# Modulation blocks as unsplit fp32 products on four column tiles, with load buffers of their own

## The chip, the core and the metric

The kernel runs on one core of a Trainium2 chip. The core has a matrix engine (TensorE, PE in the profile, with its weight loads as PEld), a vector engine (VectorE, DVE), an activation engine (ScalarE, ACT), a general one (GpSimd, POOL) and a queue that mostly issues transfers (SyncE, SP). The metric is the device time of one execution in microseconds, as a median of several.

## The reference, cut to what matters

One inference step of a two-layer encoder, everything in fp32: 256 frames of a new stream and 16 frames of each of 8 running streams, 384 tokens of 2048 features. Layer 0 mixes tokens with stick-breaking attention, layer 1 with trailing means; a SwiGLU net (5632 wide) follows each. Before every sub-layer a norm is scaled and shifted, and behind it a gate is applied; these six vectors per layer come from the conditioning vectors c, nine in all (one of the new stream, eight of the running ones):

```python
def ada_modulation(c, w, b):
    mod = jax.nn.silu(c) @ w + b          # (9, 2048) @ (2048, 12288), for each layer
    return [m[:, None, :] for m in jnp.split(mod, N_MOD, axis=-1)]

def swiglu(h, w_gate, w_up, w_down):
    return (jax.nn.silu(h @ w_gate) * (h @ w_up)) @ w_down

def trunk(x, c, ...):
    for i in range(DEPTH):
        shift1, scale1, gate1, shift2, scale2, gate2 = ada_modulation(c, w_ada[i], b_ada[i])
        h = rms_norm(x, g_mix[i]) * (1.0 + scale1) + shift1
        ...                               # layer 0: qkv, attention, w_o; layer 1: pooling mixer
        x = x + gate1 * mix
        h = rms_norm(x, g_ffn[i]) * (1.0 + scale2) + shift2
        x = x + gate2 * swiglu(h, w_gate[i], w_up[i], w_down[i])
```

The weights w_ada take 201 MB, a third of all that is read.

## The kernel before, in words

All weights are read once, in pieces of 512 x 512 (1 MB), laid out as four k-tiles of 128 x 512. A piece lands in one of the four slots of the buffer raw. Four pieces make a column of 512 outputs (a modulation block, or a part of q, k, v, gate, up); a chunk of the feed-forward net is 12 pieces (4 gate, 4 up, 4 down), and there are 11 chunks per layer.

Dense products keep fp32 precision by splitting both sides in two: ACT rounds a piece into w_hi (hi, L512), DVE writes the rest into w_lo (lo, L898), and TensorE makes three products per tile, high by high, high by low, low by high (product, to_features, to_tokens). Each of w_hi and w_lo has four slots, used in the order of the pieces.

The 48 modulation blocks come in two kinds. The first 8 (scales and shifts of layer 0) stand alone at the start: they use the same w_hi and w_lo against 18 columns, c in two parts (ada_block, L1393 and L1394). The other 40 stand between dense pieces: 12 beside QKV, 4 beside the output projection w_o, 24 beside the 11 chunks of layer 0 and the first chunk of layer 1. There a modulation piece, called a sub, follows a dense piece in turn (load_pair, mixed). Its weights are cut into three bf16 parts: w_top by ACT (L519), w_mid and again w_top by DVE (L903, L905), in the same memory as w_hi and w_lo. TensorE multiplies the three parts of each k-tile with c32 (c in three bf16 parts, 32 columns): twelve products, each on one of four column tiles of 32 output rows (ada_sub, L1408), which accumulate in one bank. After four subs ACT takes the bank out (mod_out, L540 or L542), TensorE adds the parts up and turns the block with a small product (ada_turn, L1419 or L1421), and DVE adds the bias (mod_in, L924).

The order on each engine is written by hand; semaphores count the pieces (raw_loaded per slot, hi_ready, lo_ready, sub_used) and tie the engines together. SP loads a piece when lo_ready says that its slot of raw has been split. The norms are made in four quads of four k-tiles: squares on ACT, sums on DVE, a product with ones on TensorE (norm_stats), the root, then norm_apply, in which DVE and ACT prepare the quads; the list between says which weight pieces are split in the middle of that. In a chunk, gate_out applies Silu to the four gate tiles (L804), times_up multiplies by up, POOL and ACT split the result, and down_add adds a quarter of the output to the residual x. The three functions mixed_chunk (with modulation) and dense_chunk (without) run this for FFN0, once for FFN1, and for the ten last chunks.

Of the kernel before, what the change touches and what calls it, by code (L numbers as in the profile page):

```python
# [19 lines left out]
f32 = mybir.dt.float32  # L20
f32r = mybir.dt.float32r
# [30 lines left out]
W_ADA = 0  # L52
W_QKV = 8
W_O = W_QKV + 6 * HG
W_FFN0 = W_O + 8
W_POOL = W_FFN0 + 5 * CHUNKS
W_FFN1 = W_POOL + 1
W_REST1 = W_FFN1 + 5
W_END = W_REST1 + 3 * (CHUNKS - 1)

# [9 lines left out]
C18 = 2 * NC  # L70
# [32 lines left out]
def encoder_step(nc, x_prompt, x_sample, c_prompt, c_sample, cache_k, cache_v, state_pool,  # L103
# [5 lines left out]
    with ctx:  # L109
# [34 lines left out]
        c18, _ = nxt("c18", [P, KT * C18 + 48], f32r)  # L144
        c32, _ = nxt("c32", [P, KT, C32], bf16)
# [4 lines left out]
        fold, _ = nxt("fold", [C18, NC])  # L150
        mod18, MOD = nxt("mod18", [C18, 512])
        fold32, _ = nxt("fold32", [P, NC])
# [6 lines left out]

        mod128 = at(MOD, "mod128", [P, 512])  # L160
        w_top = at(R1, "w_top", [P, 4, 2, 4, 512], bf16)
        w_mid = at(R1 + 32768, "w_mid", [P, 4, 4, 512])
        c_rest = at(H0 + 42496, "c_rest", [P, 2, KT, NC])
# [38 lines left out]
        raw_loaded = [sem(f"raw_loaded{s}") for s in range(4)]  # L202
# [5 lines left out]
        cT_done, c18_ready, parT_done, par_ready = sem("cT_done"), sem("c18_ready"), sem("parT_done"), sem("par_ready")  # L208
        top_rest = sem("top_rest")
# [54 lines left out]
        def mid_top(s):  # L264

            return w_mid[:, s].bitcast(bf16).rearrange("p k (n two) -> p k n two", two=2)[:, :, :, 1]

        parG = par[:, 2 * MODT:]
        c_hi = c18[:, 0:KT * C18].rearrange("p (k c) -> p k c", c=C18)
# [7 lines left out]
        def unit(W, n):  # L277

            return W + n // 4, n % 4
# [14 lines left out]
        BETWEEN_1 = [[], [2], [3], []]  # L294
# [12 lines left out]
        def _(sp):  # L307
            def load(W, s, src, first=False):
                if not first:
                    sp.wait_ge(lo_ready, 4 * W + s - 3)  # L310
                sp.dma_start(raw[:, s], src).then_inc(raw_loaded[s], 16)

            def load_ada(W, layer, j, first=False):
                for s in range(4):
                    load(W, s, ada_src(layer, j, s), first)

            def load_cols(W, w, col):
                for s in range(4):
                    load(W, s, rows(w[s * 512:(s + 1) * 512, ds(col, 512)]))

            load_ada(0, 0, 0, first=True)
            with sp.Fori(1, 8) as j:
                load_ada(j, 0, j)
            def load_pair(W, j, dense, layer, a):

                for n, src in ((2 * j, dense), (2 * j + 1, ada_src(layer, a, j))):
                    load(*unit(W, n), src)

            for n in range(3 * HG):
                cols = slice(n // 3 * 512 + n % 3 * D, n // 3 * 512 + n % 3 * D + 512)  # L330
                for j in range(4):
                    load_pair(W_QKV + 2 * n, j, rows(w_qkv[0, j * 512:(j + 1) * 512, cols]), 0, ADA_QKV + n)

# [19 lines left out]
            for s in range(4):  # L353
                sp.wait_ge(lo_ready, 4 * (W_O - 1) + s + 1)
                load_cache(0, s)
            sp.wait_ge(sub_used, 4 * W_O)
# [18 lines left out]

            for s in range(4):
                sp.wait_ge(kv_used, 16 * HG - 3 + s)
                src = ada_src(0, ADA_O, s // 2) if s % 2 else o_rows(0, s // 2)
                sp.dma_start(raw[:, s], src).then_inc(raw_loaded[s], 16)
            for i in range(4):  # L380
                for j in range(4):
                    if i or j >= 2:
                        load_pair(W_O + 2 * i, j, o_rows(i, j), 0, ADA_O + i)

            def load_down(W, layer, c):
                for s in range(4):
                    load(W, s, rows(w_down[layer, ds(c * 512, 512), s * 512:(s + 1) * 512]))

            def load_mixed(W, layer, c, a):

                for i, w in enumerate((w_gate, w_up)):
                    for j in range(4):
                        load_pair(W + 2 * i, j, rows(w[layer, j * 512:(j + 1) * 512, ds(c * 512, 512)]), 1, a + i)
                load_down(W + 4, layer, c)

            with sp.Fori(0, CHUNKS) as c:
                load_mixed(W_FFN0 + c * 5, 0, c, c * 2 + (ADA_FFN - 24))
            for s in range(4):
                load(W_POOL, s, rows(w_pool[0, s]))
            for j in range(2):  # L400
                load_pair(W_FFN1, j, rows(w_gate[1, j * 512:(j + 1) * 512, 0:512]), 1, ADA_LAST - 24)
# [7 lines left out]
            for j in range(2, 4):  # L409
                load_pair(W_FFN1, j, rows(w_gate[1, j * 512:(j + 1) * 512, 0:512]), 1, ADA_LAST - 24)  # L410
            for j in range(4):
                load_pair(W_FFN1 + 2, j, rows(w_up[1, j * 512:(j + 1) * 512, 0:512]), 1, ADA_LAST - 23)
# [91 lines left out]
        def _(act):  # L504
            step = Tally(act_step)

            def hi(W, subs, first=False):
                for s in subs:
                    act.wait_ge(raw_loaded[s], 16 * W + 16)
                    if not first:  # L510
                        act.wait_ge(sub_used, 4 * W + s - 3)
# [1307 lines left out]
```

## Time and profile before

| what | value |
| --- | --- |
| median of 3 runs | 3685.31 us (3678.46 to 3687.81) |
| profiled execution | 3687.03 us, of which the span is 3685.2 us |
| granted TensorE clock, mean over the span | 0.963 of full speed |
| PE, PEld, DVE, ACT, POOL busy | 3422.9, 3105.0, 2372.4, 1523.9, 183.0 us |
| read from memory | 630.5 MB, 175 GB/s over the span |

The span is what the trace shows from the first to the last instruction. A line number names a line of the kernel; an arrow out<-in names the tile written and those read. Matmuls are pipelined: a record's length holds its way through the array, so the pace of TensorE is read from the distance of starts. "idle before" is time in which the engine stood still ahead of a group, with what ended it.

### The profile page before, as it was taken

The numbers are of one execution on the slowest core, as the hardware profiler recorded it, in microseconds if no ns is written. First come the engines' busy times: TensorE is split into PE (matmuls) and PEld (weight loads), VectorE is DVE, ScalarE is ACT, GpSimd is POOL, SyncE is SP. The second block draws the span as 40 slices with busy tenths as digits, with TensorE's granted clock in tenths as the row PEclk, the third lists the DMA queues.
The fourth block names the chain that finished last, engine by engine and source line by source line (L and its number), as shares of the span: only waits on it lengthen the run. The fifth ranks groups of instructions, "written<-read, shape, count | busy, mean of one in ns | idle before, by whom it ended". The sixth has DMA issues, their size and how long they took to land.

```text
span 3685.2 us, 48571 instructions
## 1 busy us (share of the span) xinstructions
PE 3422.9 (93%) x19811; PEld 3105.0 (84%) x19811; DVE 2372.4 (64%) x1955; ACT 1523.9 (41%) x1232; POOL 183.0 (5%) x171
## 2 busy tenths in 40 slices
PE   6699998887898999999999999955999999999998
PEld 3477776666687899999999999945999999999998
DVE  6888886677678776677677776788733334444443
ACT  5644443777744534344433334434322222222221
POOL 0000000111100000000000000010000000000000
PEclk8899999999999999999999999977999999999999
DMA  7776775565565555556555555511533333333331
GB/s 265 251 243 235 250 240 200 197 208 205 175 225 174 184 194 185 190 182 205 195 192 184 188 187 196 203 65 60 206 127 126 128 123 132 128 126 124 126 125 57
DMA packets 325249, 645.18 MB, mean 175 GB/s; under 512 B 11562, under 2 KB 14130, under 8 KB 324402
## 3 DMA queue, kind: packets, MB, share of 16 engines
q1 hardware_dynamic: 317984, 630.29, 50.2%
q10 hardware_dynamic: 7194, 13.91, 1.0%
q8 instruction: 49, 0.80, 0.1%
q14 instruction: 22, 0.17, 0.0%
HBM read 630.47 MB, written 13.69 MB: 175 GB/s over the span
## 4 chain that ended last, share of the span: by engine, by line
PE 86%; DVE 7%; ACT 3%; issue 2%; DMA 1%; SPq 0%; POOL 0%; ACTq 0%; DVEq 0%; POOLq 0%
PE bank L1380 22%; PE bank L1382 21%; PE bank L1381 21%; PE bank L1462 4%; PE bank L1464 4%; PE bank L1463 4%; PE bank L1408 3%; DMA raw<-in_w_ada 1%; DVE sq_sum L941 1%; DVE w_lo L898 1%; PE bank L1419 1%; PE bank L1582 1%; PE bank L1540 1%; PE bank L1583 1%; DVE s_lo L1121 0%
## 5 line engine op out<-in xcount | busy, mean ns | idle before, releaser
L898 DVE TENSOR_TENSOR w_lo<-raw,w_hi 128x2048 fp32r<-128x2048 f32 x364 | 832.1, 2290 | 910.5 <-ACT w_hi L512 910.5
L512 ACT ACTIVATE w_hi<-raw 128x2048 fp32r<-128x2048 f32 x364 | 694.1, 1914 | 1478.9 <-PE bank L1382 1213.0
L1380 PE MATMUL bank<-h_hi,w_hi 128*128 128x384 f32 x3136 | 1066.1, 340 | 52.2 <-DVE h_lo L969 33.8
L1382 PE MATMUL bank<-h_hi,w_lo 128*128 128x384 f32 x3136 | 1054.2, 336 | 0.0
L1381 PE MATMUL bank<-h_lo,w_hi 128*128 128x384 f32 x3136 | 1053.9, 336 | 0.0
L1380 PEld LDWEIGHTS bank<-h_hi,w_hi 128*128 128x128 f32 x3136 | 593.1, 189 | 98.4 <-issue 89.0
L1381 PEld LDWEIGHTS bank<-h_lo,w_hi 128*128 128x128 f32 x3136 | 593.4, 189 | 0.0
L1382 PEld LDWEIGHTS bank<-h_hi,w_lo 128*128 128x128 f32 x3136 | 593.0, 189 | 0.0
L1380 PE MATMUL bank<-act_hi,w_hi 128*128 128x384 f32 x1408 | 472.7, 336 | 0.0
L1381 PE MATMUL bank<-act_lo,w_hi 128*128 128x384 f32 x1408 | 470.4, 334 | 0.0
L1382 PE MATMUL bank<-act_hi,w_lo 128*128 128x384 f32 x1408 | 470.4, 334 | 0.0
L903 DVE TENSOR_TENSOR w_mid<-raw,w_top 128x2048 f32<-128x2048 f32 x160 | 365.5, 2285 | 8.3 <-ACT w_top L519 8.3
L905 DVE TENSOR_TENSOR w_top<-w_mid 128x2048 bf16<-128x2048 f32 x160 | 366.7, 2292 | 5.5
L519 ACT ACTIVATE w_top<-raw 128x2048 bf16<-128x2048 f32 x160 | 303.9, 1900 | 135.9 <-PE bank L1382 128.6
L1380 PEld LDWEIGHTS bank<-act_hi,w_hi 128*128 128x128 f32 x1408 | 264.3, 188 | 5.1 <-POOL act_lo L488 4.7
L1381 PEld LDWEIGHTS bank<-act_lo,w_hi 128*128 128x128 f32 x1408 | 264.3, 188 | 0.0
L1382 PEld LDWEIGHTS bank<-act_hi,w_lo 128*128 128x128 f32 x1408 | 264.3, 188 | 0.0
L1462 PE MATMUL bank<-w_hi,h_hi 128*128 128x512 f32 x576 | 231.1, 401 | 18.4 <-DVE h_lo L969 18.4
L1464 PE MATMUL bank<-w_hi,h_lo 128*128 128x512 f32 x576 | 225.6, 392 | 0.0
L1463 PE MATMUL bank<-w_lo,h_hi 128*128 128x512 f32 x576 | 225.0, 391 | 0.0
L488 POOL TENSOR_TENSOR act_lo<-act_f,act_hi 128x384 fp32r<-128x384 f32 x88 | 88.0, 1016 | 2407.1 <-ACT act_hi L799 2406.0
L1462 PEld LDWEIGHTS bank<-w_hi,h_hi 128*128 128x128 f32 x576 | 108.5, 188 | 60.0 <-issue 38.8
(199 smaller groups left out, 3131.0 us busy)
## 6 DMA issues: line engine op xcount, KB each, us to landing
raw<-in_w_ada SPq DMA_DIRECT2D x192, 1024.0 KB, 5.7
raw<-in_w_gate SPq DMA_DIRECT2D x88, 1024.0 KB, 5.1
raw<-in_w_up SPq DMA_DIRECT2D x88, 1024.0 KB, 5.1
raw<-in_w_down SPq DMA_DIRECT2D x88, 1024.0 KB, 5.1
raw<-in_w_qkv SPq DMA_DIRECT2D x48, 1024.0 KB, 5.2
raw<-in_cache_k SPq DMA_DIRECT2D x32, 1024.0 KB, 5.4
raw<-in_cache_v SPq DMA_DIRECT2D x32, 1024.0 KB, 5.3
raw<-in_w_o SPq DMA_DIRECT2D x16, 1024.0 KB, 5.1
```

The source lines that it names most:

```text
L512: act.activation(w_hi[:, s], raw[:, s], ACT.Copy).then_inc(hi_ready, 1)
L519: act.activation(w_top[:, s, 0], raw[:, s], ACT.Copy).then_inc(hi_ready, 1)
L898: dve.tensor_tensor(w_lo[:, s], raw[:, s], w_hi[:, s].bitcast(f32), ALU.subtract).then_inc(lo_ready, 1)
L903: dve.tensor_tensor(w_mid[:, s], raw[:, s], w_top[:, s, 0], ALU.subtract).then_inc(lo_ready, 1)
L905: dve.tensor_tensor(w_top[:, s, 1], w_mid[:, s], mid_top(s), ALU.subtract).then_inc(top_rest, 1)
L1380: pe.matmul(out, w, a, start=start, stop=False)
L1381: pe.matmul(out, w, al, start=False, stop=False)
L1382: return pe.matmul(out, wl, a, start=False, stop=stop)
L1408: last = pe.matmul(bank[q:q + C32, acc_bank, :], c32[:, kt], w, start=(i < 4), stop=(i >= 3 * KT - 4))
L1462: pe.matmul(out, h_hi[:, kt, cols], w_hi[:, s, k], start=(kt == 0), stop=False)
L1463: pe.matmul(out, h_hi[:, kt, cols], w_lo[:, s, k], start=False, stop=False)
L1464: last = pe.matmul(out, h_lo[:, kt, cols], w_hi[:, s, k], start=False, stop=(kt == KT - 1))
```

## The change

All 48 blocks are computed in one way. A modulation piece isn't split any more: TensorE reads it from raw as fp32, against c32, which now holds c itself in fp32 (9 of 32 columns, the rest zero). A sub has four products, one per k-tile, each on a column tile of its own; the four tiles are added up by ada_turn as before. The passes of w_top, w_mid and c_pieces are gone, and so are w_hi and w_lo for modulation weights.

The four slots of raw are shared out: slots 0 and 1 for dense pieces, slots 2 and 3 for modulation pieces (the first 8 blocks use all four). Modulation pieces have semaphores of their own (ada_loaded, ada_used). w_hi and w_lo hold four dense pieces at all times. At the start the norm's squares and sums are spread between the first three blocks, and the first four dense pieces are split after the last of the eight blocks. In a chunk, DVE splits the following chunk's piece after down_add, where the dense chunks had it ahead of that; one function chunk replaces mixed_chunk and dense_chunk on ACT and DVE.

```diff
-        c32, _ = nxt("c32", [P, KT, C32], bf16)
+        c32, _ = nxt("c32", [P, KT, C32])
...
-        w_top = at(R1, "w_top", [P, 4, 2, 4, 512], bf16)
-        w_mid = at(R1 + 32768, "w_mid", [P, 4, 4, 512])
...
-        raw_loaded = [sem(f"raw_loaded{s}") for s in range(4)]
+        raw_loaded = [sem(f"raw_loaded{s}") for s in range(2)]
+        ada_loaded, ada_used = [sem(f"ada_loaded{s}") for s in range(4)], sem("ada_used")
...
+        def ada_slot(j):
+
+            return 2 + j % 2
...
-        BETWEEN_1 = [[], [2], [3], []]
+        BETWEEN_1 = [[], [3], [], []]
...
+            def load(d, n, src):
+
+                sp.wait_ge(lo_ready, d + (n - 1))
+                sp.dma_start(raw[:, n % 2], src).then_inc(raw_loaded[n % 2], 16)
+
+            def load_ada(a, j, layer, col):
+
+                sp.wait_ge(ada_used, a * 4 + (j - 1))
+                src = rows(w_ada[layer, j * 512:(j + 1) * 512, ds(col, 512)])
+                sp.dma_start(raw[:, ada_slot(j)], src).then_inc(ada_loaded[ada_slot(j)], 16)
...
+            for d in range(2):
+                sp.wait_ge(ada_used, 29 + d)
+                sp.dma_start(raw[:, d], qkv_rows(d)).then_inc(raw_loaded[d], 16)
+            for d in range(D_O):
+                if d + 2 < D_O:
+                    load(0, d + 2, qkv_rows(d + 2))
+                load_ada(ADA_QKV + d // 4, d % 4, 0, 512 * (ADA_QKV + d // 4))
...
+            def hi(d, n):
+
+                s = n % 4
+                act.wait_ge(raw_loaded[n % 2], d * 8 + 16 * (n // 2 + 1))
+                act.wait_ge(sub_used, d + (n - 3))
+                act.activation(w_hi[:, s], raw[:, n % 2], ACT.Copy).then_inc(hi_ready, 1)
...
+            mod_out(1, 6)
+            norm_squares(0, range(2))
+            mod_out(2, 6)
+            norm_squares(0, range(2, 4))
+            norm_std(0)
+            with act.Fori(3, 8) as a:
+                mod_out(a, 6)
+            for j in range(4):
+                act.wait_ge(raw_loaded[j % 2], 16 * (j // 2 + 1))
+                act.activation(w_hi[:, j], raw[:, j % 2], ACT.Copy).then_inc(hi_ready, 1)
             norm_apply(0)
...
-            def mid(W, s):
-
-                dve.wait_ge(hi_ready, 4 * W + s + 1)
-                dve.tensor_tensor(w_mid[:, s], raw[:, s], w_top[:, s, 0], ALU.subtract).then_inc(lo_ready, 1)
-                dve.wait_ge(lo_ready, 4 * W + s + 1)
-                dve.tensor_tensor(w_top[:, s, 1], w_mid[:, s], mid_top(s), ALU.subtract).then_inc(top_rest, 1)
...
+            with loop(dve, 3, 8, {}) as a:
                 mod_in(a, 0, a, 7)
-                lo(a + 1, [3])
-            mixed(W_QKV, 0); mixed(W_QKV, 1); mixed(W_QKV, 2)
-            mod_in(7, 0, 7, 7)
-            mixed(W_QKV, 3)
+            for n in range(4):
+                lo(0, n)
             norm_coef(0)
             own()
-            dve.wait_ge(c18_ready, 4)
-            c_pieces()
             norm_apply(0)
...
+                lo(d, 11)
+                if a is not None:
+                    dve.wait_ge(ada_done, a + 2)
                 for s in range(4):
-                    down_add(4 * W + 17 + s, s, r, layer)
-                    following(W, 20 + s)
...
+                    down_add(d + (9 + s), s, r, layer)
                     if not last:
-                        dense(W, 12 + s)
-                    down_add(4 * W + 9 + s, s, r, 1)
...
+                        lo(d, 12 + s)
...
+            def ada_sub(a, j, acc_bank, early=False, first=False):
+
+                s = j if early else ada_slot(j)
+                if j == 0 and not first:
                     pe.wait_ge(mod_ready, a)
-                pe.wait_ge(top_rest, 4 * (a - ADA_QKV) + j + 1)
+                pe.wait_ge(ada_loaded[s], a * 16 + 16 if early else ada_count(a, j))
                 for k in range(4):
-                    kt = 4 * j + k
-                    for piece, w in enumerate((w_top[:, s, 0, k], mid_top(s)[:, k], w_top[:, s, 1, k])):
-                        i = 3 * kt + piece
-                        q = C32 * (i % 4)
-                        last = pe.matmul(bank[q:q + C32, acc_bank, :], c32[:, kt], w, start=(i < 4), stop=(i >= 3 * KT - 4))
-                last.then_inc(sub_used, 1)
...
+                    q = C32 * k
+                    last = pe.matmul(bank[q:q + C32, acc_bank, :], c32[:, 4 * j + k], raw[:, s, k], start=(j == 0), stop=(j == 3))
+                last.then_inc(ada_used, 1)
```

On TensorE, at the border of two pairs in the QKV stage, the sub stood like this before (w_top and w_mid are the bf16 parts, w_hi and w_lo the halves of the dense piece, c_62 is c32):

```order
L1464 MATMUL bank<-w_hi,h_lo 128x512
L1408 MATMUL bank<-w_top,c_62 32x512
L1408 MATMUL bank<-w_mid,c_62 32x512
L1408 MATMUL bank<-w_top,c_62 32x512 x2
L1408 MATMUL bank<-w_mid,c_62 32x512
L1408 MATMUL bank<-w_top,c_62 32x512 x2
L1408 MATMUL bank<-w_mid,c_62 32x512
L1408 MATMUL bank<-w_top,c_62 32x512 x2
L1408 MATMUL bank<-w_mid,c_62 32x512
L1408 MATMUL bank<-w_top,c_62 32x512
L1462 MATMUL bank<-w_hi,h_hi 128x512
```

The same place of the changed kernel (raw is the load buffer, c_61 is c32):

```order
L1379 MATMUL bank<-w_hi,h_hi 128x512
L1380 MATMUL bank<-w_lo,h_hi 128x512
L1381 MATMUL bank<-w_hi,h_lo 128x512
L1330 MATMUL bank<-raw,c_61 32x512 x4
L1379 MATMUL bank<-w_hi,h_hi 128x512
L1380 MATMUL bank<-w_lo,h_hi 128x512
```

Twelve products of the sub have become four, at the same place between the dense ones. On DVE, at the end of the first 8 blocks and ahead of the first norm_apply, there stood before (modT takes the bias, coef are the norm's coefficients, c_62 and c_rest belong to c_pieces):

```order
L898 TENSOR_TENSOR w_lo<-raw,w_hi 128x2048
L924 TENSOR_TENSOR modT<-bank,par 128x36
L903 TENSOR_TENSOR w_mid<-raw,w_top 128x2048
L905 TENSOR_TENSOR w_top<-w_mid 128x2048
L932 SCALAR_TENSOR_TENSOR coef<-modT,par 128x144
L991 MEMSET c_62 128x256
L993 CAST c_62<-c_rest 128x16x9
L995 TENSOR_TENSOR c_rest<-c_rest,c_62 128x144
L997 CAST c_62<-c_rest 128x16x9
L999 TENSOR_TENSOR c_62<-c_rest,c_62 128x16x9
L956 TENSOR_TENSOR nbuf<-x,rsb 128x1536
```

And now:

```order
L888 TENSOR_TENSOR modT<-bank,par 128x36
L89 REGISTER_ALU
L89 COMPARE_AND_BRANCH
L882 TENSOR_TENSOR w_lo<-raw,w_hi 128x2048 x4
L896 SCALAR_TENSOR_TENSOR coef<-modT,par 128x144
L927 TENSOR_TENSOR nbuf<-x,rsb 128x1536
```

All four dense passes now stand between the last bias and the coefficients; before, three of the four pieces of the first two pairs were done ahead of the last bias.

## Rows read from the trace of the kernel before

**Rows 1.** The page, parts 1 and 4: busy us, and the chain by engine.
```profile
PE 3422.9 (93%) x19811; PEld 3105.0 (84%) x19811; DVE 2372.4 (64%) x1955; ACT 1523.9 (41%) x1232; POOL 183.0 (5%) x171
...
PE 86%; DVE 7%; ACT 3%; issue 2%; DMA 1%; SPq 0%; POOL 0%; ACTq 0%; DVEq 0%; POOLq 0%
```
**Rows 2.** Stretches: busy us by engine, granted clock, DMA share, GB/s.
```profile
44.00:60.00 16.00, 7.60 (x14) 2.99 (x15) 13.70 (x7) 7.19 (x6) 0.00 (x0) 0.58 0.22 69
...
82.00:106.00 24.00, 19.52 (x81) 11.99 (x81) 18.09 (x11) 16.10 (x10) 0.00 (x0) 0.86 0.95 337
...
1240.00:1350.00 110.00, 110.00 (x692) 103.90 (x691) 77.64 (x59) 44.13 (x29) 3.98 (x4) 1.00 0.56 192
```
**Rows 3.** Timeline of ACT: Silu of the gate, two mixed and two late chunks.
```profile
1353.50 1.45 ACT L804 ACTIVATE act_f<-bank 128x1536 f32<-128x1536 f32 x1 [4.31 <-PE bank L1382]
...
1463.09 1.45 ACT L804 ACTIVATE act_f<-bank 128x1536 f32<-128x1536 f32 x1 [4.31 <-PE bank L1382]
...
2799.86 1.46 ACT L804 ACTIVATE act_f<-bank 128x1536 f32<-128x1536 f32 x1 [6.40 <-PE bank L1382]
2899.70 1.46 ACT L804 ACTIVATE act_f<-bank 128x1536 f32<-128x1536 f32 x1 [6.40 <-PE bank L1382]
```
**Rows 4.** Timeline of TensorE (start, length): one sub in a mixed chunk.
```profile
1701.34 0.34 PE L1382 MATMUL bank<-h_hi,w_lo 128*128 128x384 f32 x1
1701.61 0.39 PE L1408 MATMUL bank<-w_top,c 128*32 128x512 bf16 x1
...
1701.83 0.39 PE L1408 MATMUL bank<-w_mid,c 128*32 128x512 bf16 x1
...
1702.06 0.40 PE L1408 MATMUL bank<-w_mid,c 128*32 128x512 bf16 x1
...
1702.38 0.45 PE L1380 MATMUL bank<-h_hi,w_hi 128*128 128x384 f32 x1
1702.66 0.34 PE L1381 MATMUL bank<-h_lo,w_hi 128*128 128x384 f32 x1
```
**Rows 5.** Timeline of TensorE: the products around a sub in QKV.
```profile
189.99 0.39 PE L1464 MATMUL bank<-w_hi,h_lo 128*128 128x512 f32 x1
...
191.09 0.50 PE L1462 MATMUL bank<-w_hi,h_hi 128*128 128x512 f32 x1
191.43 0.40 PE L1463 MATMUL bank<-w_lo,h_hi 128*128 128x512 f32 x1
```
**Rows 6.** Timeline of TensorE: fp32 products of the attention, and a turn.
```profile
992.94 1.02 PE L1569 MATMUL bank<-sp_buf,tri 128*128 128x512 f32 x2
993.79 1.02 PE L1570 MATMUL bank<-later,ones 128*128 128x512 f32 x2
...
1727.41 0.95 PE L1419 MATMUL bank<-fold,mod 128*128 128x9 f32 x8
1728.22 0.42 PE L1380 MATMUL bank<-act_hi,w_hi 128*128 128x384 f32 x1
```
**Rows 7.** Timeline of DVE: last bias, coefficients, first normed quad.
```profile
146.94 0.19 DVE L924 TENSOR_TENSOR modT<-bank,par 128x36 f32<-128x36 f32 x1
...
151.57 0.30 DVE L932 SCALAR_TENSOR_TENSOR coef<-modT,par 128x144 f32<-128x144 f32 x1
...
159.66 1.75 DVE L969 TENSOR_TENSOR h_lo<-nbuf,h_hi 128x1536 fp32r<-128x1536 f32 x1
```
**Rows 8.** Timeline of DVE: the two modulation passes inside the fourth norm.
```profile
2548.66 2.28 DVE L903 TENSOR_TENSOR w_mid<-raw,w_top 128x2048 f32<-128x2048 f32 x1
2550.97 2.29 DVE L905 TENSOR_TENSOR w_top<-w_mid 128x2048 bf16<-128x2048 f32 x1
```
**Rows 9.** The page, parts 5 and 6: dense passes, and a load's time to land.
```profile
L898 DVE TENSOR_TENSOR w_lo<-raw,w_hi 128x2048 fp32r<-128x2048 f32 x364 | 832.1, 2290 | 910.5 <-ACT w_hi L512 910.5
L512 ACT ACTIVATE w_hi<-raw 128x2048 fp32r<-128x2048 f32 x364 | 694.1, 1914 | 1478.9 <-PE bank L1382 1213.0
...
raw<-in_w_gate SPq DMA_DIRECT2D x88, 1024.0 KB, 5.1
```

More of the change, by code:

```diff
@@ L307, in _ @@
         def _(sp):
[L308 to L319, printed above, removed]
@@ L379, in _ @@
[L379 to L394, printed above, removed]
@@ L396, in _ @@
[L396 to L399, printed above, removed]
+                if s < 2:
+                    sp.dma_start(raw[:, s], o_rows(0, s)).then_inc(raw_loaded[s], 16)
+                else:
+                    sp.dma_start(raw[:, s], ada_src(0, ADA_O, s - 2)).then_inc(ada_loaded[s], 16)
+            for n in range(16):
+                i, j = (n + 2) // 4, (n + 2) % 4
+                load(D_O, n + 2, o_rows(i, j) if i < 4 else gate_rows(0, 0, j))
+                if n >= 2:
+                    load_ada(ADA_O + n // 4, n % 4, 0, 512 * (ADA_O + n // 4))
@@ new lines, in load_mixed @@
+            def load_mixed(d, layer, col, a, ada_col, following):
+                for n in range(12):
+                    if n + 2 < 4:
+                        load(d, n + 2, gate_rows(layer, col, n + 2))
+                    elif n + 2 < 8:
+                        load(d, n + 2, up_rows(layer, col, n - 2))
+                    elif n + 2 < 12:
+                        load(d, n + 2, down_rows(layer, col, n - 6))
+                    else:
+                        load(d, n + 2, following(n - 10))
+                    if n < 8:
+                        load_ada(a + n // 4, n % 4, 1, ada_col + 512 * (n // 4))
@@ L400, in _ @@
+            with sp.Fori(2, CHUNKS + 1) as c:
+                load_mixed(c * 12 + (D_FFN0 - 24), 0, c * 512 - 1024, c * 2 + (ADA_FFN - 4), c * 1024 - 2048,
+                           lambda j: gate_rows(0, c * 512 - 512, j))
+            load_mixed(D_POOL - 12, 0, FF - 512, ADA_LAST - 2, 512 * (ADA_LAST - 26), lambda j: rows(w_pool[0, j]))
+            for j in range(2, 4):
+                load(D_POOL, j, rows(w_pool[0, j]))
             for j in range(2):
-                load_pair(W_FFN1, j, rows(w_gate[1, j * 512:(j + 1) * 512, 0:512]), 1, ADA_LAST - 24)
+                load(D_FFN1, j, gate_rows(1, 0, j))
@@ L592, in _ @@
             act.activation(csil[:], crow[:], ACT.Silu).then_inc(silu_c, 1)
-            hi(0, range(4), first=True)
-            hi(1, range(3))
-            mod_out(4, 0, 6, first=True, three=False)
-            hi(1, [3])
+            mod_out(0, 6, first=True)
             for i in range(1, 12, 2):
@@ L1472, in _ @@
             last.then_inc(cT_done, 1)
-            pe.wait_ge(c18_ready, 4)
-            ada_block(0, 0, 6, first=True)
+            pe.wait_ge(c32_ready, 2)
+            for j in range(4):
+                ada_sub(0, j, 6, early=True, first=True)
             pe.wait_ge(par_loaded, 16 * 7)
@@ L1490, in _, with early_block @@
             pe.wait_ge(par_ready, 1)
[L1491 to L1493 removed]
+            ada_turn(0, 7, first=True)
+            def early_block(a):
+                for j in range(4):
+                    ada_sub(a, j, 6, early=True)
+                ada_turn(a, 7)
+            early_block(1)
+            early_block(2)
             norm_stats(0)
[L1495 to L1497 removed]
+            with pe.Fori(3, 8) as a:
+                early_block(a)
             def qkv_block(n):
                 g, i = n // 3, n % 3
[L1502 removed]
+                a = ADA_QKV + n
                 if i == 2:
```

512 lines of the change are left out of this document (198 added, 314 removed).

## The prediction

> **What bounds the kernel now.** I read the page first, then the stretches, then single instructions. The page: TensorE is busy 93% of the span and holds 86% of the chain that ended last [rows 1]. So an edit pays on this chain only where TensorE waits, or where TensorE itself gets less to do. The stretches: in a chunk of the first feed-forward net TensorE is busy 110 of 110 us at full clock, while DVE is busy 77.6 us and the DMA engines 0.56 of the time; from 82 to 106 us it is the other way round, with DMA at 0.95 and 337 GB/s and TensorE busy 19.5 of 24 us [rows 2]. So the change, which takes work from DVE and ACT everywhere and changes TensorE's work on the modulation blocks, must be costed twice: once for the 40 blocks that lie between dense weights (160 subs of four k-tiles), where every microsecond of TensorE is a microsecond of the span, and once for the first 8 blocks.
>
> **What a sub costs now.** The starts of the gate's Silu are 109.59 us apart in a chunk with two modulation blocks, and 99.84 us apart in a chunk without [rows 3]. The dense work is the same, so eight subs and two turns cost 9.75 us. A turn goes from 1727.41 to 1728.22, 0.81 us, and the product after it starts slowly by about a tenth, 0.90 in all [rows 6]; that leaves (9.75 - 1.80) / 8 = 0.99 us for a sub. A single one confirms it: dense products follow each other at 0.173 us (99.84 us / 576), the last one before the sub starts at 1701.34, the next could have started at 1701.51 and starts at 1702.38, and its follower comes 0.28 instead of 0.17 us later: 0.87 + 0.11 = 0.98 [rows 4]. In the QKV stage the same reading gives 191.09 - 189.99 - 0.23 = 0.87 and 0.34 - 0.23 = 0.11 again [rows 5]. Inside, the twelve bf16 products start in three rounds at 1701.61, 1701.83 and 1702.06: the four column tiles do run abreast, a round in 0.22 us [rows 4]. So 0.66 us of a sub is work and 0.33 us is the passage from the full array to four narrow tiles and back.
>
> **What a sub will cost.** The new sub has four fp32 products instead of twelve bf16 ones. The trace has no fp32 product on a column tile; the nearest rows are fp32 products of the full array with 512 columns. Each stands there as two records ("x2") and takes 993.79 - 992.94 = 0.85 us, 0.425 us for a record [rows 6]. An instruction of the program has both records next to each other, on one and the same tile: first tile 0 twice, then tile 1 twice, and so on. The bounds are therefore:
> abreast, all four at once: 0.85 + 0.33 = 1.18 us;
> one after another: 4 x 0.85 + 0.33 = 3.73 us;
> without the passage at all: 0.85 us.
> I take a value between, from the order of the records. TensorE's starts in rows 4 to 6 stand in the order of the program, none overtakes another. If that holds, the second record of tile 0 can't start before the first has left tile 0, at 0.425; the first of tile 1 stands behind it in the queue and starts with it, not before; the second of tile 1 starts at 0.85 together with the first of tile 2. It is a staircase of five steps: 5 x 0.425 = 2.13, and with the passage 2.46 us. Each sub then costs 1.47 us more than the 0.99 of now, and the 160 subs (48 in QKV, 16 in the output projection, 96 in twelve chunks) 1.47 x 160 = **235 us**.
>
> The Trainium skill bears on this choice from both sides. Its page "TensorE: Matmul & The Clock Gate", section "Step-by-step: what each phase is for", says that only weight loads are pulled ahead and that matmuls stay in program order; by that rule the sub is the staircase, 235 us. Its page "TensorEngine Tiling (Array Packing)", section "Key Properties", says that different tiles can load weights and multiply in parallel; read as full independence it gives the abreast sub, 30 us. The bf16 rounds of rows 4 agree with both, since there neighbours in the queue never share a tile.
>
> **Work that goes away.** Per sub DVE loses two passes of 2.3 us (w_mid and w_top) [rows 8], and ACT one. In the long stages they lie beside TensorE, which never waits there, so I cost their removal at nothing. It counts around the norms. In the fourth DVE sets the pace: the two passes at 2548.66 and 2550.97 stand before the first normed quad is ready [rows 8], and one dense pass of 2.29 us [rows 9] takes their place. That is 2.3 us at once, and about as much over the next three quads; around the second norm it is a little. I take **-5 us** (between 0 and -9).
>
> **The first 8 blocks.** Today the last bias of this stage is added at 146.94, the coefficients are made at 151.57, and the first normed quad is ready at 159.66 + 1.75 = 161.41, when QKV can start [rows 7]. A block of 4 MB at 337 GB/s takes 12.4 us, and DMA at 0.95 has little to give [rows 2]. What the change can gain is the hole from 44 to 60 us, 69 instead of 337 GB/s [rows 2], some 12.7 us, because the squares and sums of the norm are now spread over the blocks and a load buffer is free as soon as TensorE has read it. Besides, four of the six megabytes that are loaded ahead for QKV before 147 us now come later, 12 us more. So the last bias would come near 122 us. But then two dense pieces are loaded in turn into the only two dense buffers: ACT's pass (1.91 us) and DVE's (2.29) on the first two, only then the loads of the third and fourth (5.1 us and more to land), then two more passes, and all four DVE passes stand on its queue ahead of the coefficients. That is about 18 us: coefficients at 140, and the normed quad 8 to 10 us later at 148. I take **-14 us**. Bounds: -25 if the two late loads were hidden; +22 if TensorE's clock, 0.86 in this stage now [rows 2], falls to half: a block of 17 steps then takes 17 x 0.85 plus some 2.8 us for the evacuation and the turn, 17.3 instead of 12.3 us, and seven blocks lose 35.
>
> **What is moved and costs nothing.** Dense weights get two load buffers instead of four in the late chunks. A buffer's round is the load (5.1 us), ACT's pass (1.9) and DVE's (2.3), 9.3 us, against two dense pieces on TensorE of 99.84 / 12 = 8.3 us each; the split buffers still hold four pieces. Without that cover each piece would lose the difference, some 1 us on 120 pieces; I don't expect it. DVE now adds a quarter to the residual before it splits the next piece, in place of after: about 3 + 2.3 us, with three more pieces, 25 us, before TensorE needs it. On SP each modulation load now stands between two dense loads and waits for the sub two before it; TensorE needs the dense piece queued behind it two pieces, over 16 us, later. The attention, the pool mixer and the ten late chunks keep their work.
>
> **The sum.** The profiled execution took 3687.0 us with a span of 3685.2, 1.7 us above the median of the three. 3687.0 + 235 - 14 - 5 = 3903, against the median **3901 us**, 5.9% slower. Own range of this case: with 0.20 us for the passage and the best start 3865, with 0.45 us and the slow start 3961.
>
> **The rivals.**
> Abreast: the four tiles overtake each other's queue. For it: the three even rounds of rows 4. Against it: every start in program order. Sub 1.18 us, +30 us: 3687.0 + 30 - 19 = 3698, 3696 against the median, 0.3% slower, at the edge of what can be measured (about 0.3% either way).
> Abreast without the passage (the end on the other side): if besides the tiles need not wait for the full array to empty, at each of the 160 entries and exits, a sub costs 0.85 us, -22 us: 3644 us, 1.1% faster. The change pays only below (19 / 160) + 0.99 = 1.11 us a sub. Against it: the 0.33 us are there 160 times today, at the same borders.
> One after another: fp32 products share something and tiles don't overlap at all. Sub 3.73 us, +438 us; the first blocks take 16 x 0.85 and 2 us, 15.6 us in place of 12.3, so the start loses about 10: 4128 us. For it: no fp32 product on a narrow tile is in the trace.
> In between, pairs of tiles or the like: 3720 to 3860.
>
> **How the numbers follow.** Staircase 0.67, in between 0.08, abreast 0.12, without the passage 0.05, one after another 0.08. Faster by over 0.3% gets the whole fourth case and a little of the third: 0.06. Within 0.3%: about half of the abreast case, 0.07. Slower: 0.87. The range leaves out the two ends, 0.13, and a little at its borders: from below the abreast case, 3690, to the staircase's upper end, 3965.
>
> **What would show it.** In the profile after: in a sub the records of the fp32 products start at five times 0.43 us apart, with two of them together at the middle ones (abreast: two times; one after another: eight). The Silu starts of a chunk with modulation are 99.84 + 8 x 2.46 + 1.8 = 121.3 us apart (abreast 111.1, one after another 131.5), those without stay at 99.84. A QKV pair takes 9.18 + 1.47 = 10.65 us. The first QKV product comes near 148 us. DVE's busy time falls by 160 x 4.58 + 32 x 2.29 = 806 us to about 1570 without the span getting shorter. I am wrong if the narrow records overtake each other, if late chunks get longer than 99.84 us (the two buffers), or if the granted clock falls in stages that have 1.00 now.

## The result, and the profile after

The changed kernel takes 3698.67 us (median of 7 runs, 3696.34 to 3700.11), the kernel before 3685.31: a ratio of 1.0037, 95% interval 1.0025 to 1.0049. It is slower by 13.4 us, 0.4%. The forecast was 3901 us; the rival "abreast" had 3696. The profiled run takes 3698.19 us with a span of 3696.5.

The page's busy times and chain, beside [rows 1]:

```profile
PE 3436.4 (93%) x19171; PEld 3060.9 (83%) x19171; DVE 1582.7 (43%) x1596; ACT 1180.1 (32%) x1042; POOL 181.3 (5%) x160
...
PE 87%; DVE 5%; ACT 3%; DMA 2%; issue 2%; SPq 0%; POOL 0%; ACTq 0%; DVEq 0%; POOLq 0%
```
DVE lost 790 us of work and ACT 344, and the span got longer: TensorE is 87% of the chain, as against 86% before. Its new line there is L1330, the fp32 products.

The timeline of TensorE around one sub of a mixed chunk (start, length, both in us), the answer to [rows 4]:

```profile
1700.64 0.34 PE L1320 MATMUL bank<-h_hi,w_lo 128*128 128x384 f32 x1
1700.90 1.07 PE L1330 MATMUL bank<-raw,c 128*32 128x512 f32 x8
1701.90 0.45 PE L1318 MATMUL bank<-h_hi,w_hi 128*128 128x384 f32 x1
1702.18 0.34 PE L1319 MATMUL bank<-h_lo,w_hi 128*128 128x384 f32 x1
```
All eight records of the sub lie within 1.07 us. The next full-array product starts 1701.90 - 1700.64 = 1.26 us after the last one; without the sub it would have been 0.17, so the gap is 1.09, and its follower comes 0.28 instead of 0.17 later: 1.20 us for the sub. Asked for the stretches from 1700.93 to 1701.0 and from 1701.6 to 1701.9 alone, the same timeline shows how many records are under way, and the weight loads (PEld) show when all eight were taken up:

```profile
1700.90 0.64 PE L1330 MATMUL bank<-raw,c 128*32 128x512 f32 x4
...
1701.36 0.61 PE L1330 MATMUL bank<-raw,c 128*32 128x512 f32 x4
...
1700.90 0.16 PEld L1330 LDWEIGHTS bank<-raw,c 128*32 128x32 f32 x8 [0.25 <-issue]
```
Four records start together at 1700.90, though the program has tile 0, tile 0, tile 1, tile 1 and so on. The other four follow together, 0.46 us later. There are two times, as the rival said, and not five. The records name no tile; that the four lie on four tiles is read from the first and the third experiment, where one tile starts one record at a time and two tiles start two.

Starts of the gate's Silu (ACT), mixed chunks and late ones, as in [rows 3]:

```profile
1347.11 1.45 ACT L801 ACTIVATE act_f<-bank 128x1536 f32<-128x1536 f32 x1 [6.33 <-PE bank L1320]
1458.46 1.45 ACT L801 ACTIVATE act_f<-bank 128x1536 f32<-128x1536 f32 x1 [6.33 <-PE bank L1320]
...
2711.43 1.46 ACT L801 ACTIVATE act_f<-bank 128x1536 f32<-128x1536 f32 x1 [6.40 <-PE bank L1320]
2811.26 1.46 ACT L801 ACTIVATE act_f<-bank 128x1536 f32<-128x1536 f32 x1 [6.40 <-PE bank L1320]
```
A mixed chunk has 111.35 us instead of 109.59, a late one 99.83 as before. By the prediction's own formula a sub costs (111.35 - 99.84 - 1.80) / 8 = 1.21 us.

The start, on DVE: last bias, the four dense passes, the coefficients, beside [rows 7]; and the first QKV product on TensorE, after and, in the last line, before:

```profile
111.06 0.20 DVE L888 TENSOR_TENSOR modT<-bank,par 128x36 f32 x1 [8.98 <-PE bank L1339]
112.63 2.29 DVE L882 TENSOR_TENSOR w_lo<-raw,w_hi 128x2048 fp32r<-128x2048 f32 x1 [1.38 <-ACT w_hi L611]
...
127.45 2.29 DVE L882 TENSOR_TENSOR w_lo<-raw,w_hi 128x2048 fp32r<-128x2048 f32 x1 [3.13 <-ACT w_hi L611]
129.66 0.30 DVE L896 SCALAR_TENSOR_TENSOR coef<-modT,par 128x144 f32<-128x144 f32 x1
...
138.14 0.77 PE L1379 MATMUL bank<-w_hi,h_hi 128*128 128x512 f32 x1 [27.27 <-DVE h_lo L940]
...
161.56 0.77 PE L1462 MATMUL bank<-w_hi,h_hi 128*128 128x512 f32 x1 [18.41 <-DVE h_lo L969]
```
The last bias comes 35.9 us earlier than in [rows 7], and the first QKV product 23.4 us earlier.

How the 23.4 us turn into a loss, by marks that both traces have (us, after minus before):

| mark | before | after | lead (-) or lag |
|---|---|---|---|
| first QKV product | 161.56 | 138.14 | -23.4 |
| first transpose of the attention | 625.35 | 613.99 | -11.4 |
| first product of the output projection | 1019.99 | 1009.38 | -10.6 |
| first Silu, first feed-forward net | 1243.91 | 1235.77 | -8.1 |
| first Silu, second net | 2593.46 | 2603.76 | +10.3 |
| first late Silu | 2700.02 | 2711.43 | +11.4 |

48 subs of QKV at 1.21 - 0.99 = 0.22 us give back 10.6, 16 of the output projection 3.5, 12 mixed chunks of 1.76 give back 21.1: 35.2 us against the 23.4 that the start had won. That leaves 11.8 us, and the last mark has 11.4. The 0.4 us between them hide small terms that cancel: the first two marks lie 1.5 us further apart than the subs alone would give, in the main because TensorE waits 12.11 us in place of 10.30 for a transfer ahead of the attention; the attention is 0.8 us longer; and 2.7 us are won behind it, around the norms.

### The profile page after: what moved, and what is told of

The parts are those of the page before. It is cut to its first block, busy times and chain, and to the rows that moved or that the text cites. A ratio compares the mean times of both kernels' runs of the same rounds, so it can differ in the third digit from the quotient of the medians.

```text
span 3696.5 us, 46329 instructions
## 1 busy us (share of the span) xinstructions
PE 3436.4 (93%) x19171; PEld 3060.9 (83%) x19171; DVE 1582.7 (43%) x1596; ACT 1180.1 (32%) x1042; POOL 181.3 (5%) x160
## 4 chain that ended last, share of the span: by engine, by line
PE 87%; DVE 5%; ACT 3%; DMA 2%; issue 2%; SPq 0%; POOL 0%; ACTq 0%; DVEq 0%; POOLq 0%
PE bank L1318 22%; PE bank L1320 21%; PE bank L1319 21%; PE bank L1330 5%; PE bank L1379 4%; PE bank L1380 4%; PE bank L1381 4%; DMA raw<-in_w_ada 2%; DVE sq_sum L904 1%; PE bank L1339 1%; PE bank L1461 1%; PE bank L1503 1%; DVE s_lo L1071 1%; PE bank L1504 1%; DVE w_lo L882 0%
## 5 line engine op out<-in xcount | busy, mean ns | idle before, releaser
L882 DVE TENSOR_TENSOR w_lo<-raw,w_hi 128x2048 fp32r<-128x2048 f32 x332 | 760.0, 2290 | 1272.3 <-ACT w_hi L529 1262.9
L529 ACT ACTIVATE w_hi<-raw 128x2048 fp32r<-128x2048 f32 x328 | 628.3, 1916 | 1711.0 <-PE bank L1320 1427.8
L1330 PE MATMUL bank<-raw,c 128*32 128x512 f32 x1536 | 220.4, 652 | 19.1 <-DMA raw<-in_w_ada 18.6
L947 DVE TENSOR_TENSOR tmp_s<-bank,modT 128x512 f32<-128x512 f32 x96 | 66.2, 690 | 272.7 <-PE bank L1320 272.7
L952 DVE SCALAR_TENSOR_TENSOR x<-bank,modT,x 128x256 f32<-128x256 f32 x384 | 158.4, 474 | 0.0
```

Source lines behind the costliest of these rows:

```text
L529: act.activation(w_hi[:, s], raw[:, n % 2], ACT.Copy).then_inc(hi_ready, 1)
L882: dve.tensor_tensor(w_lo[:, s], raw[:, n % 2], w_hi[:, s].bitcast(f32), ALU.subtract).then_inc(lo_ready, 1)
L947: step.mark(dve.tensor_tensor(tmp_s[:].rearrange("p k (b t) -> p k b t", b=STREAMS), ps[:, :, PROMPT:TOK].rearrange("p k (b t) -> p k b t" ...
L952: step.mark(dve.scalar_tensor_tensor(xv, ps[:, k, 0:PROMPT], mod[:, k, 0:1], xv, ALU.mult, ALU.add))
L1330: last = pe.matmul(bank[q:q + C32, acc_bank, :], c32[:, 4 * j + k], raw[:, s, k], start=(j == 0), stop=(j == 3))
```

## The experiments

All stand beside runs of the kernel before on the same chip (medians 3685.83 for the first four, 3686.36 for the others). The first three are one run each, so they are read by their chunk periods and records. A chunk is the distance of two Silu starts in the first feed-forward net.

**All products on one tile.** Does a second record of a tile wait, and at what price?

```
-                    q = C32 * k
-                    ... start=(j == 0), stop=(j == 3))
+                    q = 0
+                    ... start=(j == 0 and k == 0), stop=(j == 3 and k == 3))
```
(in this run and the next two, ACT's evacuation and the turn take only the tiles that are used)

> The changed kernel with all four fp32 products of a sub on column tile 0, so nothing can run abreast; the turn adds up one tile in place of four. Free tiles (a record waits only for records on its own tile; a sub costs 0.425 us times the records on the fullest tile, and about 0.36 us for the passage, as 1.21 = 0.85 + 0.36 in the changed kernel): 8 records, 3.40 + 0.36 = 3.76 us a sub, a mixed chunk 99.84 + 1.8 + 8 x 3.76 = 131.7 us, 160 x 2.55 = +408 us between the dense weights, and some 20 to 40 us more in the first 8 blocks, where TensorE becomes the bound: 4130 us. If fp32 records of a narrow tile were shorter than those of the full array, the chunk would come out nearer 120 us and the total nearer 3900.

4158.7 us, chunk 132.19 us, the first QKV product at 181.27. The sub is 3.82 us, close to the 3.76 expected. The total is 29 us longer than expected: the subs cost 418 us instead of 408, and the start 43 us (181.27 - 138.14), more than the 20 to 40 expected, with TensorE busy 23.3 of 24 us from 82 to 106. The sub on TensorE's timeline, and the stretch from 1692.5 to 1692.7 alone, with one record under way:

```profile
1692.42 3.62 PE L1330 MATMUL bank<-raw,c 128*32 128x512 f32 x8
...
1692.42 0.62 PE L1330 MATMUL bank<-raw,c 128*32 128x512 f32 x1
```

**Two tiles, in turn.** The same eight records, neighbours in the queue on different tiles.

```
-                    q = C32 * k
-                    ... start=(j == 0), stop=(j == 3))
+                    q = C32 * (k % 2)
+                    ... start=(j == 0 and k < 2), stop=(j == 3 and k >= 2))
```


> The changed kernel on two column tiles, products in the order tile 0, 1, 0, 1. Free tiles: four records on each tile, 1.70 + 0.36 = 2.06 us a sub, chunk 118.1 us, 160 x 0.85 = +136 us: 3835 us. Strict order with the halves of a product next to each other (the staircase of the prediction): 5 steps, 2.13 + 0.36 = 2.49 us, chunk 121.6, 3903 us. Strict order, but with the halves sorted (first all four first halves, then all four second ones): 4 steps, as free tiles, 3835 us.

3842.27 us, chunk 118.41 us: a sub of 2.10 us.

**Two tiles, the first two k-tiles on one, the others on the other.** Only the order in the queue differs from the run before.

```
-                    q = C32 * k
-                    ... start=(j == 0), stop=(j == 3))
+                    q = C32 * (k // 2)
+                    ... start=(j == 0 and k % 2 == 0), stop=(j == 3 and k % 2 == 1))
```


> The changed kernel on two column tiles, products in the order tile 0, 0, 1, 1. Free tiles: again four records on each tile, 2.06 us a sub, chunk 118.1 us, 3835 us, no different from the alternating order, and records of both tiles start together. Strict order, halves next to each other: 7 steps, 2.98 + 0.36 = 3.34 us, chunk 128.4 us, 4040 us. Strict order with sorted halves: 5 steps, 2.49 us, chunk 121.6, 3903 us.

3846.24 us, chunk 118.46 us. This run decides between the theories. In strict order the second tile's four records would stand behind the first tile's four, and the chunk would be near 128, or 121.6 if all first halves of the products went ahead of all second halves; it is the same as with alternating tiles. The total is 4 us above the run before, of which 1.8 are there already at the first QKV product (141.73 and 139.95); the rest has not been taken apart. The eight records again lie in one row, half as long as on one tile. The second line is the stretch from 1697.0 to 1697.3 alone, the others are the sub's weight loads:

```profile
1696.98 1.92 PE L1330 MATMUL bank<-raw,c 128*32 128x512 f32 x8
...
1696.98 0.63 PE L1330 MATMUL bank<-raw,c 128*32 128x512 f32 x2
...
1696.98 0.15 PEld L1330 LDWEIGHTS bank<-raw,c 128*32 128x32 f32 x4 [0.25 <-issue]
1697.44 0.12 PEld L1330 LDWEIGHTS bank<-raw,c 128*32 128x32 f32 x2 [0.31 <-issue]
1697.87 0.12 PEld L1330 LDWEIGHTS bank<-raw,c 128*32 128x32 f32 x2 [0.31 <-issue]
```
Two records start together, and four weight loads, though the first four records in the program are all for one tile.

**Subs in pairs.** Half as many passages between full array and tiles, the same records.

```
-                    ada_sub(a, j, 6)
+                    if j % 2:
+                        ada_sub(a, j - 1, 6)
+                        ada_sub(a, j, 6)
```
(the same in the output projection and in the mixed chunks)

> The changed kernel with the subs of a block merged two by two: nothing between sub 0 and 1, nor between sub 2 and 3 (they come behind the second and the fourth dense piece). If the 0.36 us are paid once for each passage from the full array to narrow tiles and back, two subs cost 4 x 0.425 + 0.36 = 2.06 in place of 2.42 us: 80 x 0.36 = 29 us less, 3670 us, chunk 109.9 us, faster than the kernel before by 0.4%. If they are paid for each sub, or if a pair waits for its second load: 3699 us or more.

3679.77 us, ratio to the kernel before 0.9987 (0.9978 to 0.9996), chunk 110.39 us (mean of ten, 110.28 to 110.53). Two thirds of the forecast gain are there, 19 of 29 us. In a mixed chunk TensorE now waits once, which it did not in the changed kernel:

```profile
1706.02 1.92 PE L1330 MATMUL bank<-raw,c 128*32 128x512 f32 x16
1708.36 0.45 PE L1318 MATMUL bank<-act_hi,w_hi 128*128 128x384 f32 x1 [0.41 <-POOL act_lo L505]
```
The releaser POOL is only the last link. ACT's timeline shows the first: its pass on a dense piece waits for the load,

```profile
1701.96 1.92 ACT L529 ACTIVATE w_hi<-raw 128x2048 fp32r<-128x2048 f32 x1 [3.44 <-DMA raw<-in_w_down]
1706.70 1.45 ACT L796 ACTIVATE act_hi<-act_f 128x384 fp32r<-128x384 f32 x3 [2.82 <-DVE act_f L1206]
```
DVE's dense pass on that piece stands in its queue ahead of the multiplication that makes the activations, so a late load makes them late. That load stands on SP's queue behind a modulation load that now waits for a whole pair: from 1458 to 1568 us, SP's longest wait for a sub is 20.1 us here and 11.8 in the changed kernel.

**Pairs, dense loads first.** The test of that reading: SP issues dense, dense, modulation, modulation.

```
-                    if n < 8:
-                        load_ada(a + n // 4, n % 4, 1, ada_col + 512 * (n // 4))
+                    if n < 8 and n % 2:
+                        for e in (n - 1, n):
+                            load_ada(a + e // 4, e % 4, 1, ada_col + 512 * (e // 4))
```
(the same in QKV and the output projection)

> The changed kernel with its subs merged two by two, as in the run with pairs (chunk period 110.34, 3679.8 us), and besides, the loads issued as dense, dense, modulation, modulation, so that no dense load stands behind a modulation load that waits for a pair. Theory: the 0.41 us that TensorE waited for the last quarter of the activations in each chunk goes: period 109.9 us, total 3679.8 - 12 x 0.4 = 3675, and less if QKV and the attention's first loads gain too (to 3670). Rival: that wait came from something else than the order of the loads (POOL or DVE): period 110.3, 3680.

3669.93 us, ratio 0.9957 (0.9944 to 0.9971), chunk 109.93 us. The wait is gone, the 3670 us forecast for pairs are reached, and a pair of subs costs (109.93 - 101.64) / 4 = 2.07 us where two single ones cost 2.42: 0.35 us for the passage saved.

**One bf16 product for each k-tile.** It splits the sub into passage and records. It leaves out the lower halves of the modulation weights and of c, so it does not compute the same.

```
-        c32, _ = nxt("c32", [P, KT, C32])
+        c32, _ = nxt("c32", [P, KT, C32], bf16)
...
-                    ... c32[:, 4 * j + k], raw[:, s, k], ...
+                    ... c32[:, 4 * j + k], raw[:, s].bitcast(bf16).rearrange("p k (n two) -> p k n two", two=2)[:, k, :, 1], ...
```


> The changed kernel, with c in bf16 and one bf16 product for a k-tile that reads only the upper halves of the fp32 weights in the load buffer; left out for all 48 modulation blocks: the lower halves of the weights and of c. It splits the new sub of 1.21 us (chunk period 111.35 us) into passage and records. If the sub is 0.33 us of passage and the rest records that lie abreast, one bf16 round of 0.22 us instead of two fp32 records of 0.43 leaves 0.55 to 0.58 us: period 99.84 + 1.8 + 8 x 0.56 = 106.1 us, total 3698.7 - 160 x 0.65 = 3595 us. Rival 1, the strided 16-bit read is as slow as an fp32 record: 0.43 + 0.33 = 0.76, period 107.7, total 3627. Rival 2, what bounds a chunk is no longer TensorE but the load of 14 or so pieces more: period stays 111, total 3699. First QKV product near 138 us in every case, because the stage before it is bound by the loads.

3587.3 us, ratio 0.9734 (0.9717 to 0.9752), chunk 105.94 us (1296.37, 1402.31, 1508.26): a sub of 0.54 us. With 0.22 for the round, taken from [rows 4], the passage is 0.32. The first QKV product came at 133.93, not at the 138 expected.

**The norm in one piece.** The first norm's squares and sums ahead of block 1, in place of spread over blocks 1 and 2.

```
             mod_out(0, 6, first=True)
...
+            norm_squares(0)
+            norm_std(0)
             mod_out(1, 6)
-            norm_squares(0, range(2))
             mod_out(2, 6)
-            norm_squares(0, range(2, 4))
-            norm_std(0)
```
(DVE and TensorE alike)

> The changed kernel with the squares and sums of the first norm in one piece ahead of block 1, as in the kernel before, in place of spread over blocks 1 and 2. The last bias comes at 111.1 us in the changed kernel and at 146.9 in the kernel before. Theory: about half of that gain is the two holes in the loads (44 to 48 and 51 to 67 us in the kernel before), and the norm in front of the sub of block 1 makes them: with the norm in one piece, some 25 us pass between the turn of block 0 (32.9 us) and the first read of block 1, while only four pieces can be loaded, so the last bias comes 8 to 16 us later, 119 to 127 us, and the total is 3707 to 3715 us. Rival: the buffers that come free without a split hide the norm; last bias 111, total 3699.

3709.53 us, ratio 1.0066 (1.0048 to 1.0084). Last bias at 121.71, first QKV product at 148.89: both 10.7 us later than in the changed kernel, and the end is 10.9 us later. The DMA view shows what the spreading is worth. It cuts the stretch from 30 to 80 us into 40 slices of 1.25 us: busy tenths and GB/s, then the sum. Kernel before:

```profile
DMA  9984999999810059910000000000003899999999
GB/s 383 383 323 87 292 406 372 364 254 395 316 46 0 0 90 303 405 41 0 0 0 0 0 13 0 0 0 0 0 0 74 285 408 383 377 339 382 351 406 377
DMA packets 4941, 9.82 MB, mean 196 GB/s; under 512 B 154, under 2 KB 154, under 8 KB 4940
```
The changed kernel:

```profile
DMA  9970899999999999999998000599999999999999
GB/s 385 388 285 16 161 405 401 410 382 388 388 387 383 388 388 390 385 383 388 390 385 306 2 0 13 97 319 400 295 362 357 392 410 403 395 388 383 388 387 388
DMA packets 8275, 16.45 MB, mean 329 GB/s; under 512 B 255, under 2 KB 255, under 8 KB 8273
```
The norm in one piece:

```profile
DMA  9970000000000000289999999999999999999999
GB/s 383 390 275 2 0 0 0 0 0 0 0 0 0 0 0 0 36 254 401 411 403 385 387 385 390 385 387 385 390 385 387 387 388 400 375 393 385 390 385 387
DMA packets 6226, 12.39 MB, mean 248 GB/s; under 512 B 191, under 2 KB 191, under 8 KB 6224
```
Before, the loads stop from 51 to 67 us. With the norm in one piece they stop just as long, earlier; spread, about 5 us are left. The changed kernel is 16.45 - 12.39 = 4.06 MB ahead at 80 us, which is 10.5 us at the 387 GB/s of the last slices: the whole difference.

**The first 8 blocks alone.** One part of the change, on the kernel before; the 40 other blocks keep their bf16 pieces.

```
+            for j in range(4):
+                sp.dma_start(raw[:, j], ada_src(0, 0, j)).then_inc(ada_loaded[j], 16)
+            with sp.Fori(1, 8) as a:
+                for j in range(4):
+                    sp.wait_ge(ada_used, a * 4 + (j - 3))
+                    sp.dma_start(raw[:, j], ada_src(0, a, j)).then_inc(ada_loaded[j], 16)
-            load_ada(0, 0, 0, first=True)
-            with sp.Fori(1, 8) as j:
-                load_ada(j, 0, j)
...
```
(and on ACT, DVE and TensorE the changed kernel's code for these blocks and the first norm)

> One part of the change alone: the first 8 blocks as fp32 products on four column tiles straight from the load buffers, with the norm's squares and sums spread over the blocks; the 40 blocks between dense weights stay in bf16 pieces as in the kernel before (0.99 us a sub). Theory: the start gains 161.56 - 138.14 = 23.4 us, as in the changed kernel, and nothing behind it takes it back, since TensorE is the bound there: first QKV product near 138, mixed period 109.6, total 3685.8 - 23 = 3662 us. Rival: the gain is given back before the attention (its start in the changed kernel was only 11.3 us earlier, of which 48 subs x 0.21 us = 10 explain all but 2): total 3673 to 3685.

3661.46 us, ratio 0.9937 (0.9923 to 0.9951): the fastest version here that computes everything, by the medians 24.9 us faster than the kernel before. The chunk has 109.62 us as before. The first QKV product comes at 133.28 (138 expected), and of its lead of 28.3 us nearly all stays: 27.9 at the attention (597.46 against 625.35), 27.0 at the first late Silu (2673.02 against 2700.02). Little behind the start takes it back.

## Why the prediction was wrong, point by point

**The step that failed** is "from the order of the records": that the second record of tile 0 stands in front of the first of tile 1 and holds it. Instead of the staircase of 2.46 us a sub costs 1.21, and of the 235 us there came 35. The runs fit a different rule: a tile takes its records in turn, and the tiles don't wait for each other's.

An entry is one passage into the tiles and back, with what is done between. The 0.435 us for a record are fitted to the first and the last row, (3.82 - 1.21) / 6; the two rows between test them.

| records on the busiest tile of an entry | fp32, us an entry | with 0.435 each, left for the passage |
|---|---|---|
| 2 (the change) | 1.21 | 0.34 |
| 4 (two tiles, in turn and grouped) | 2.10 | 0.36 |
| 4 (a pair of subs on four tiles) | 2.07 | 0.33 |
| 8 (one tile) | 3.82 | 0.34 |

The evidence that I gave for program order could not bear it. In [rows 4 to 6] no record that could have started stood behind one that waited for its own tile: in the bf16 rounds neighbours are on different tiles, and elsewhere all use the full array. Starts in order there say nothing of a queue with a blocked head. That the rows couldn't tell the two apart was written down, and yet abreast got a chance of 0.12 and the staircase 0.67.

The Trainium skill, "TensorE: Matmul & The Clock Gate", section "Step-by-step: what each phase is for", which says that matmuls stay in program order, does not hold across column tiles in these traces: four records start together at 1700.90 with other records between them in the program, and the grouped order costs 118.46 us a chunk against 118.41. The Trainium skill, "TensorEngine Tiling (Array Packing)", section "Key Properties", with its independent tiles, agrees with the trace; that a change of tiling mode drains the engine, also stated there, is in line with the 0.33 to 0.36 us of each entry. That the drain is the cause was not tested by itself.

**Right: the passage and the record.** 0.33 us for the passage and 0.425 for a record were read from rows of before; six programs give 0.32 to 0.36 for the passage, and the five with fp32 products 0.435 for a record. The "abreast" sub of 1.18 was 1.21. The weight loads show where the passage lies: between dense products a load starts 0.18 us ahead of its product (1700.46 and 1700.64), at both ends of the sub only together with it (1700.90 and 1701.90). That abreast's total, 3696, lies within 3 us of the measured one is partly luck: the subs cost 5 us more than its 30, and the start and the rest gave 5 us more than its 19.

**Right in kind, too small: the first blocks,** -14 forecast (bounds -25 and +22), -23.4 measured. The stretch behind the last bias was right: coefficients 18.6 us after it (18 forecast), the first QKV product 8.5 us later (8 to 10). The last bias itself came at 111.1 instead of 122, for two reasons in the sum. The hole was read in a window that ends at 60 us, and so cost at 12.7; the DMA row shows that it goes on to 67. And "DMA at 0.95 has little to give" was wrong: from 82 to 106 us the windows, against [rows 2], give (third row)

```profile
44.00:60.00 16.00, 12.89 (x40) 4.74 (x44) 6.50 (x6) 5.14 (x5) 0.00 (x0) 0.50 0.87 320
60.00:82.00 22.00, 15.10 (x88) 4.74 (x84) 2.67 (x3) 1.20 (x2) 0.00 (x0) 0.66 0.95 340
82.00:106.00 24.00, 19.88 (x96) 5.28 (x88) 0.39 (x2) 1.20 (x2) 0.00 (x0) 0.58 1.05 387
```
387 GB/s at a share of 1.05, not 337 at 0.95. The mean of [rows 2] hid a gap. The DMA view of the kernel before for the same 24 us, in slices of 0.6 us, has it from 91 to 94:

```profile
DMA  9999999999999983019899999999989999999999
GB/s 321 283 369 393 393 369 399 403 406 393 358 369 355 362 314 119 38 48 157 232 355 406 410 406 352 375 386 331 229 297 379 338 369 379 399 416 403 376 362 416
```
The five low slices alone miss 0.8 MB against 387 GB/s, two thirds of what the window misses. SP's queue waits six times for DVE's passes from 82 to 100 us, 13.6 us in all. By the DMA view, 6.63 MB of lead at 80 us are 17.1 us at 387 GB/s, the faster stretch after it adds 24 x 50 / 387 = 3.1, and the four megabytes that are loaded later 12 (the forecast's estimate): 32 of the 35.9 us. The rest I have not taken apart. Nor is it settled why the same eight blocks end at 111.06 here, 111.39 in the second run with pairs, 107.70 where they stand alone and 106.97 with bf16.

**The clock: the fall came, the loss didn't.** It did fall in this stage, to means of 0.50 to 0.66 of full speed in the three rows above. But the +22 us belonged to 17 steps in a row. On TensorE's timeline from 60 to 80 us a sub at full clock and two at the lower of the two levels (granted clock 0.50 from 72 to 77 us) are

```profile
65.91 1.06 PE L1330 MATMUL bank<-raw,c 128*32 128x512 f32 x8 [0.77 <-DMA raw<-in_w_ada]
...
72.81 1.93 PE L1330 MATMUL bank<-raw,c 128*32 128x512 f32 x8 [0.78 <-DMA raw<-in_w_ada]
75.53 1.93 PE L1330 MATMUL bank<-raw,c 128*32 128x512 f32 x8 [0.79 <-DMA raw<-in_w_ada]
```
1.93 us in place of 1.06, and they still wait 0.79 us for the next piece, which comes every 2.72 us.

**Work around the norms,** -5 forecast (0 to -9). The table of marks leaves about -3 once the subs between two marks are taken off: -1.9 around the second norm (-10.6 + 20 x 0.22 = -6.2 against -8.1) and -1.0 over the stretch with the third and the fourth, which these marks don't separate (-8.1 + 88 x 0.22 = 11.3 against 10.3).

**Moved at no cost: right.** Late chunks stay at 99.84 us with two dense buffers. The "some 1 us on 120 pieces" was a slip: two buffers in turn leave each 9.3 us round the time of two dense pieces, 16.6 us. DVE's busy time fell to 1583 (about 1570 forecast), with no gain on the span in the long stages. In a mixed chunk DVE is busy 40.84 us instead of 77.64, ACT 29.04 instead of 44.13, and TensorE 110 of 110 as before:

```profile
1240.00:1350.00 110.00, 110.00 (x650) 101.52 (x649) 40.84 (x42) 29.04 (x21) 4.07 (x4) 1.00 0.54 187
```

**The break-even of 1.11 us a sub** was a sound way to put the question. With the true start and the 0.4 us that all other terms leave it is (23.4 + 0.4) / 160 + 0.99 = 1.14; the sub is 1.21, and in pairs it is (110.39 - 101.64) / 8 = 1.09, or 1.04 with dense loads first: both fall on the other side, as the two runs do.

## What to carry to other kernels

Where one engine is the bound, cost a change by what that engine does: in the long stages the work taken from DVE, most of its 790 us, bought nothing, and 0.22 us more on TensorE 160 times cost 35. When small products on column tiles stand between products of the full array, pay the passage seldom: put several small ones together, but then look at the load queue, where a load that waits for the group holds back those behind it. And where a change has one part at the start and another in the steady loop, run each alone: here the start is worth 25 us and the loop costs 35.

## What the runs showed of the hardware

Records of different column tiles pass each other: with tile 0 twice, then tile 1 twice in the program, four records start within 0.03 us (all are under way by 1700.93), and a grouped order of two tiles costs the same as an alternating one (118.46 and 118.41 us a chunk). All eight weight loads of a sub lie within 0.16 us at its start; with four records for each of two tiles only four loads do, and the others follow in twos. And sixteen DMA engines at a mean share of 0.95 were not full: the same queue moved 387 GB/s, 15% more, in the changed kernel. The mean of 337 GB/s before held slices of up to 416 GB/s and a gap of 3 us, and the queue was waiting for DVE (13.6 us from 82 to 100 us); in the changed kernel buffers come free without a pass on two other engines.
